# Four of the twelve modulation pieces of the next layer move into the router

### Which function is being tuned?

```python
def ada_mod(cvec, w_ada, b_ada, n):
    m = jax.nn.silu(cvec) @ w_ada[:, :n * D_MODEL] + b_ada[:n * D_MODEL]
    return jnp.split(m, n, axis=-1)

# one layer of the second block, for tokens (512) and context (256)
sh1, sc1, gt1, sh2, sc2, gt2 = ada_mod(c, w_ada[l], b_ada[l], 6)
hx = modulate(rms_norm(h_x, g_mix[l]), sh1, sc1)
u, gate, z, xbc, dt_raw = split_proj(hx @ p["w_in"])            # the projection
h_x = h_x + gt1 * mixer_output(u, gate, z, xs, bm, cm, dt, ...) # conv + state-space + w_out
h_x = h_x + gt2 * hier_moe(modulate(rms_norm(h_x, g_ffn[l]), sh2, sc2), p)  # router, 16 experts, top 2
```

### Which lines change?

Pieces 4 and 5 leave the `z` part of the projection. The state-space stage now computes pieces 4 to 7 in its first four steps (before: 6 to 11 in six steps). Pieces 8 to 11 are computed between the router's steps on TensorE. Their weights go into slots 2, 3, 1 and 0 when the decay rows and the output weights have left them, and the first experts' weights are loaded after these pieces. The bias add moves from the state-space stage to behind the second pair of experts, and TensorE's wait for it goes; the bank `ada_t` stays in `kept` until the same place.

```diff
@@ pe_ada_turn
             if n == NADA - 1:
-                kept.discard(bank_of["ada_t", l])
+                if l == 0:
+                    kept.discard(bank_of["ada_t", l])
@@ the places of the pieces in layer 0
         def ada_in2(l):
-            return ({0: 0, 1: 1, 2: 2, 3: 3}, {1: 4, 3: 5}) if l < LAYERS - 1 else ({}, {})
+            return {n: n for n in range(4)} if l < LAYERS - 1 else {}
         def ada_ssd(l):
-            return {n: 6 + n for n in range(6)} if l < LAYERS - 1 else {}
+            return {n: 4 + n for n in range(4)} if l < LAYERS - 1 else {}
@@ pe_in2, the z part (act_in2 loses its act_ada likewise)
-                pe_ada(l, ada_in2(l)[1], n)
+                pe_ada(l, {}, n)
@@ pe_ssd, after the last ydiag
                 pe_out2_first(l, xt[n])
-            PE.wait_ge(*at("ada_t", l, "drained"))
             pe_gate_rows(l, 16)
@@ dve_ssd
             dve_ydiag(l, ready)
-            if l < LAYERS - 1:
-                dve_ada_bias(l + 1)
@@ new
+        def pe_router_ada(l, n):
+            if l == LAYERS - 1:
+                return
+            if n > 8:
+                pe_ada_turn(l + 1, n - 1)
+            if n < NADA:
+                pe_ada_sum(l + 1, n)
+
+        def act_router_ada(l, n):
+            if l < LAYERS - 1:
+                act_ada_row(l + 1, n)
@@ pe_router
                 i.then_inc(*fill("logit_sum", l, which))
+            pe_router_ada(l, 8)
             ps = claim("logits", l)
...
             pe_gate_rows(l, 40)
+            pe_router_ada(l, 9)
             ps = claim("ranks", l)
...
             PE.matmul(ps[:, NE * n_t:NE * n_t + NE], ones, r["before"][:, n_t, :], start=True, stop=True).then_inc(*fill("ranks", l))
+            pe_router_ada(l, 10)
             for part_of, a, b in (("slots", 0, NE), ("extra_slots", NE, NSL)):
...
                 i.then_inc(*fill(part_of, l))
+                if part_of == "slots":
+                    pe_router_ada(l, 11)
+            pe_router_ada(l, 12)
@@ act_router: piece 8 after the copies of the logit sums, the others last
+            act_router_ada(l, 8)
             ACT.wait_ge(*at("group_dif", l))
...
             act_gate_rows(l, 40)
+            for n in range(9, NADA):
+                act_router_ada(l, n)
@@ pe_experts, dve_experts
+                if s == 2 and l < LAYERS - 1:
+                    kept.discard(bank_of["ada_t", l + 1])
...
                 if s == 2:
                     dve_places(l)
+                    if l < LAYERS - 1:
+                        dve_ada_bias(l + 1)
@@ slots and loads
-            ada_slot[1, n] = (2, 3)[n % 2] if n < 6 else (1, 0)[n % 2]
+            ada_slot[1, n] = (2, 3, 2, 3, 1, 0, 1, 0, 2, 3, 1, 0)[n]
@@ set_before_ssd: what the decay rows wait for
-            return ("ada_sum", l + 1, 4 + j) if l < LAYERS - 1 else met2(l, ("u", "xbc4")[j])
+            return ("ada_sum", l + 1, 2 + j) if l < LAYERS - 1 else met2(l, ("u", "xbc4")[j])
@@ sp_out2: the first 8 pieces here
-                for n in range(NADA):
+                for n in range(8):
@@ sp_experts
-            SP.wait_ge(*at(*last_ydiag(l)))
+            freed = [last_ydiag(l), last_ydiag(l), ("out2", l, 0, mts[l][-1]), ("out2", l, 1, mts[l][-1])]
+            if l < LAYERS - 1:
+                for n in range(8, NADA):
+                    SP.wait_ge(*at(*freed[n - 8]))
+                    sp_load(ada_slot[l + 1, n], ins["w_ada_2"][l + 1][:, n * 512:(n + 1) * 512], 512, "ada", l + 1, n)
+                    freed[n - 8] = ("ada_sum", l + 1, n)
+            SP.wait_ge(*at(*freed[0]))
             load_gu(0, None)
+            SP.wait_ge(*at(*freed[1]))
             load_dn(0, None)
             load_dn(1, None)
             for s in (1, 2):
-                SP.wait_ge(*at("out2", l, s - 1, mts[l][-1]))
+                SP.wait_ge(*at(*freed[s + 1]))
                 load_gu(s, None)
```

More of the change, by code:

```diff
@@ L956, in pe_in2 @@
                 pe_features(l, "xbc0", f)
-                pe_ada(l, ada_in2(l)[0], f)
+                pe_ada(l, ada_in2(l), f)
             PE.wait_ge(*at("w", "in2", l, "z"))
@@ L998, in act_in2 @@
                 act_chunks(l, [c])
-                act_ada(l, ada_in2(l)[0], c)
+                act_ada(l, ada_in2(l), c)
             act_ln_square(l, 0)
@@ L1005, in act_in2 @@
                 ACT.activation(zs[:, t, :], bank("z", l, t)[:], AF.Silu).then_inc(*drain("z", l, t))
-                act_ada(l, ada_in2(l)[1], n)
                 if n == 1:
```

### What did one profiled run look like?

One profiled execution on the slowest core, in us unless ns is written; L12 is line 12 of the kernel. 1 busy time (PEld: TensorE's weight loads), 2 busy tenths in 40 slices (PEclk: granted clock), 3 DMA queues, 4 the chain that ended last, 5 costly groups with the idle time before them and its releaser, 6 DMA issues.

```text
span 1716.8 us, 15468 instructions
## 1 busy us (share of the span) xinstructions
PE 1522.2 (89%) x5530; PEld 817.3 (48%) x5530; DVE 787.9 (46%) x1667; ACT 414.6 (24%) x970; POOL 199.9 (12%) x257
## 2 busy tenths in 40 slices
PE   5999999999999988999589999629999889599991
PEld 2446455446555445654344444224554654344440
DVE  2332255225996854623633322176946452423224
ACT  3122355231012356431200000052013821100001
POOL 2221000010000013211111110120000412111102
PEclk9999999999999998999789999859999899699996
DMA  7658300221114314602269999551102021399974
GB/s 279 200 178 313 123 1 1 77 99 49 61 65 155 112 49 147 235 11 74 98 237 361 360 360 346 195 202 49 49 0 85 14 98 62 129 316 363 362 274 173
DMA packets 159274, 273.07 MB, mean 159 GB/s; under 512 B 12869, under 2 KB 88277, under 8 KB 159189
## 3 DMA queue, kind: packets, MB, share of 16 engines
q1 hardware_dynamic: 143492, 217.30, 36.6%
q0 software_dynamic: 8064, 29.36, 4.7%
q10 hardware_dynamic: 7632, 25.31, 3.7%
HBM read 245.74 MB, written 26.21 MB: 158 GB/s over the span
## 4 chain that ended last, share of the span: by engine, by line
PE 80%; DVE 7%; ACT 6%; issue 3%; DMA 3%; POOL 1%; POOLq 0%; DVEq 0%; SPq 0%; ACTq 0%
PE psum L874 17%; PE psum L1984 14%; PE psum L371 14%; PE psum L2000 7%; PE psum L1640 6%; PE psum L630 4%; PE psum L288 2%; PE psum L1975 2%; ACT arena L1343 2%; PE psum L1613 1%; DMA arena<-expert_out,arena 1%; PE psum L614 1%; PE psum L299 1%; PE psum L592 1%; PE psum L1295 1%
## 5 line engine op out<-in xcount | busy, mean ns | idle before, releaser
L874 PE MATMUL psum<-arena 128*128 128x512 f32 (+1 forms) x864 | 297.9, 506 | 0.0
L371 PE MATMUL psum<-arena 128*128 128x512 f32 (+1 forms) x608 | 254.3, 574 | 2.3 <-DVE arena L684 1.2
L1984 PE MATMUL psum<-arena 128*128 128x512 f32 x576 | 251.7, 595 | 0.0
L874 PEld LDWEIGHTS psum<-arena 128*128 128x128 f32 x864 | 163.6, 190 | 134.5 <-issue 125.8
L371 PEld LDWEIGHTS psum<-arena 128*128 128x128 f32 x608 | 113.4, 190 | 135.9 <-issue 133.0
L1984 PEld LDWEIGHTS psum<-arena 128*128 128x128 f32 x576 | 110.2, 192 | 137.6 <-issue 137.6
L2000 PE MATMUL psum<-arena 128*128 128x512 f32 x288 | 131.0, 597 | 4.1 <-issue 3.0
L2024 ACT ACTIVATE arena<-psum 128x256 f32<-128x256 f32 x36 | 13.8, 384 | 421.6 <-PE psum L1984 421.6
L1640 PE MATMUL psum<-arena 128*128 128x512 f32 x256 | 111.6, 593 | 2.9 <-DVE arena L1562 2.0
L1059 DVE SCALAR_TENSOR_TENSOR arena<-arena 128x512 f32<-128x512 f32 x120 | 90.2, 752 | 4.3
L2000 PEld LDWEIGHTS psum<-arena 128*128 128x128 f32 x288 | 51.8, 190 | 59.9 <-issue 59.9
(11 more groups left out here) (308 smaller groups left out, 1885.6 us busy)
## 6 DMA issues: line engine op xcount, KB each, us to landing
arena<-in_w_ada SPq DMA_DIRECT2D x24, 2048.0 KB, 8.0
arena<-in_w_gate SPq DMA_DIRECT2D x36, 1024.0 KB, 6.0
arena<-in_w_up SPq DMA_DIRECT2D x36, 1024.0 KB, 9.7
arena<-in_w_down SPq DMA_DIRECT2D x36, 1024.0 KB, 10.8
arena<-in_w_in SPq DMA_DIRECT2D x16, 2048.0 KB, 8.7
expert_out<-arena ACTq DMA_DIRECT2D x36, 512.0 KB, 7.6
arena<-in_w_out SPq DMA_DIRECT2D x6, 2048.0 KB, 7.6
tokens<-arena ACTq DMA_DIRECT2D x10, 512.0 KB, 5.2
```

Of the source, the lines that this page charges most:

```text
L371: i = PE.matmul(ps[:, 0:width], xT[:, k, t * P:(t + 1) * P], w[:, k, cols:cols + width], start=k == 0, stop=k == KC - 1)
L874: i = PE.matmul(ps[:, 0:n], w[:, k, f * P:(f + 1) * P], hT[:, k, ts[0] * P:ts[0] * P + n], start=k == 0, stop=k == KC - 1)
L1984: i = PE.matmul(ps[:], gxT[s % 2][:, k, :], w_gu[s % 3][:, k, :], start=k == 0, stop=k == KC - 1)
```

### How long did it take before?

| what | value |
|---|---|
| time, median of 3 | 1716.57 us (1715.79 to 1719.47) |
| the profiled execution's own time | 1718.16 us |
| span of the profile | 1716.8 us |
| TensorE busy | 1522.2 us (89%) |
| VectorE, ScalarE, GpSimd busy | 787.9, 414.6, 199.9 us |
| granted clock of TensorE, whole span | 0.944 |
| `z` part of the projection, 585 to 617 us: TensorE busy, clock | 32.00 of 32 us, 1.00 |
| state-space steps, 641 to 717 us | 67.17 of 76 us, 0.91 |
| end of that stage, 717 to 745 us | 26.31 of 28 us, 0.94 |
| router, 834 to 869 us | 16.26 of 35 us, 0.60 |
| first experts, 869 to 1000 us | 130.65 of 131 us, 0.99 |

### What was predicted before the run?

Layer 0 was taken as bound by TensorE in the projection and by VectorE's small steps in the router. Terms: -5.3 - 2.8 + 1.0 + 1.9 + 0.9 - 0.5 = -4.8 us, so 1711.8 us, range 1707 to 1716.5.

### Faster or slower?

About level: a run takes 0.18% less time than it did.

| | kernel before | changed kernel |
|---|---|---|
| time, median of 20 runs each | 1718.53 us | 1715.45 us |
| lowest to highest | 1715.27 to 1722.12 | 1711.75 to 1718.22 |
| ratio, 95% interval | | 0.9982 [0.9974, 0.9989] |
| span of the profile | 1716.8 us | 1713.4 us |

A forecast was written before the change was run, and what follows sets the result against it.

The forecast's parts named there:

- The outcome I gave the best chance: Whole kernel: faster by over 0.2%, chance 0.64; within 0.2% had 0.25, slower by over 0.2% had 0.11.
- Two pieces in the projection, 5.3 us: Layer 0 projection: two sums of 1.85 us and turns of 0.79 us leave an unbroken TensorE run, all 5.3 us gained.
- Two sums fewer in the state-space steps give little: Layer 0 state-space steps: a chain of ScalarE and VectorE, so two TensorE sums fewer inside them give little.
- The end of that stage gives 2.5 to 3 us: State-space stage's end: last turn and bias add leave the path between last product and next outer product, 2.5 to 3 us.
- The bias wait: State-space stage's end: the outer product starts at 717.14, after the bias add L316; this wait goes with the change.
- The bank held until the experts costs 1 us: Gate rows: three banks left instead of four, so the fourth row waits for ScalarE, +1 us.
- Piece 8 ahead of the logits costs its sum, 1.9 us: Router: before the logits TensorE had no idle time, so piece 8 delays the whole VectorE chain, +1.9 us.
- Pieces 9, 10 and 11 fall into idle time: Router: piece 9 (2.9 us) fits idle 3.44 us, piece 10 idle 4.85 us, piece 11 a longer gap.
- The last turn costs 0.9 us: Router's end: the last turn stands on TensorE before the experts, +0.9 us.
- A busier TensorE gives 0.5 us: TensorE's clock: more work may keep it up, -0.5 us.
- First weights asked for later, but in time: First experts: their weights are loaded later, about 842 to 868, and expected in time.
- The strongest rival, 1719 us by slow pieces and late weights: Router: lower clock, pieces 8 to 10 outrun gaps by 6 us; late weights, gathers 5 us. Slower by over 0.2%: 0.11.

### Why was the prediction right in direction and within its range, and where a step failed?

The forecast was 4.8 us less, 1711.8 us. Measured were 3.1 us less, ratio 0.9982 [0.9974, 0.9989], 1715.45 us against 1718.53 us. The outcome I gave the best chance, faster by over 0.2%, was not reached by a little.

The time itself was missed by 3.65 us, of which 1.96 us come from the median of the kernel before, 1716.57 us when the forecast was made and 1718.53 us beside the changed kernel. That the sum came within 1.7 us is in part luck. The end of the state-space stage gave 2.3 us less than the 2.8 taken for it, while the projection and the state-space steps together gave 1.5 us more than forecast.

**Main cause.** The kernel is faster because two of the twelve pieces left the projection, where TensorE never waits: the stretch from the norm's square sums to the cumulative sums went from 44.55 to 38.66 us. With the sums, copies and turns of two pieces put back there (done a second time, all other places as changed, and the bank of the turned rows given back one pair of experts later), the kernel took 1718.75 us, ratio 1.0018 [1.0008, 1.0028] to the kernel before, so 6.2 us above the changed kernel by the ratios (3.4 us by the two profiled executions, with the projection 5.89 us longer). The rest of the change is a loss on balance, in the two profiled executions: router +2.8 us, a PSUM bank less +1.0 us, the two stretches of the state-space stage -1.4 us.

- *Two pieces in the projection, 5.3 us.* Right, a little small: 5.89 us. I had added a sum of 1.85 and a turn of 0.79 us for each piece. The other 0.6 us is in the z products themselves: five groups of 16 take 34.42 us in one run (610.70 - 576.28), and took 34.99 us broken up by the pieces (40.31 us from 576.55 to 616.86, less 2 x 1.85 for the sums and 2 x 0.81 for the turns). So a piece was worth 2.94 us.
- *Two sums fewer in the state-space steps give little.* Right: 0.95 us up to the last diagonal product, which ScalarE and VectorE time.
- *The end of that stage gives 2.5 to 3 us, as the last turn and the wait for the bias go.* **This step failed:** the stretch gave 0.46 us (23.31 instead of 23.77 us), and at most 2.1 us in the four other kernels with the same gap. The wait did go, but the pieces taken out of the last two steps left TensorE idle for 4.68 us ahead of the last diagonal product. The granted clock over the next 10.4 us was 0.58, so the diagonal product took 3.65 instead of 2.00 us and the next output products 5.33 instead of 4.77 us. With 16 unused products put into the gap, the same instructions ran at 1.00 in 6.2 us, the stretch took 19.75 instead of 23.31 us, and the kernel took 1713.97 us, ratio 0.9969 [0.9958, 0.9981], about 2 us less with more work. That interval overlaps the changed kernel's a little, and the faster stretch is the firmer evidence. I had treated removed work as worth zero at worst; here it had been keeping the clock at its upper level, 2.4 GHz (granted clock 1.00 from 700 to 712.3 us in the kernel before). The Trainium skill says the same of the default state ("TensorE: Matmul & The Clock Gate", section "What's actually happening"): "the default state is throttled, and activity releases the throttle." The two traces agree, 0.58 against 1.00 for the same 28 instructions. The trace of the kernel before already had the case: in layer 1, where no pieces stand in this stage, 4.71 us of idle time stand ahead of a diagonal product of 3.64 us.
- *The bias wait.* It was read as a fixed order, bias before outer product. It was a wait for a PSUM bank: with that bank held longer in the kernel before, and no piece moved, the outer product followed at once, with the bias add where it had been (one profiled run).
- *The bank held until the experts costs 1 us.* Right: 8.66 became 9.70 us, and 9.86 us in the kernel before with only that bank held.
- *Piece 8 ahead of the logits costs its sum, 1.9 us.* Right: the logits came 1.86 us later after the logit sums. With the router's pieces one place later that delay was gone, and the kernel took 1714.49 us, ratio 0.9968 [0.9957, 0.9979], about 2 us below the changed kernel, with intervals that overlap a little.
- *Pieces 9, 10 and 11 fall into idle time.* Right: 0.80, 2.12 and 5.63 us of idle time were left behind them, the last although the sum of piece 11 ran slow (3.50 us at a granted clock of 0.54).
- *The last turn costs 0.9 us.* Mis-sized: in its place after an idle stretch it ran at the lower clock, 1.2 GHz (granted clock 0.50), and took 1.85 us. With the pieces already one place later and this turn moved ahead of the extra slots' product as well, it took 1.05 us in idle time, and the stretch was 1.7 us shorter, but the first experts' products took 15.05 instead of 14.11 us; the time was no different (0.9970 against 0.9968).
- *A busier TensorE gives 0.5 us.* Not shown. From the logits to the extra slots' product the router took 24.75 us instead of 25.71, at a granted clock of 0.77 over the router instead of 0.60. But the kernel before with only the bank held, whose router has no pieces, took 24.73 us there as well, at 0.65. So the 0.96 us can be the spread from one execution to the next.
- *First weights asked for later, but in time.* Right: no wait stands before the first experts.
- *The strongest rival, 1719 us by slow pieces and late weights.* It did not come: piece 8's sum took 2.12 us, and those of pieces 9 and 10 took 1.92 and 1.93 us and fitted.

**Left open.** What the idle gap costs varies: the stage's end took 23.31 us in the changed kernel and 21.65, 21.72, 22.98 and 23.25 us in four kernels with a gap of 4.3 to 4.8 us in the same place. The Trainium skill ("TensorE: Matmul & The Clock Gate", section "What's actually happening") calls the number of matmuls that run at the lower clock at a kernel's start run-variable. These traces show such a spread behind a gap inside a kernel: in the same stretch of 10.4 us the granted clock was 0.58 in one kernel and 0.73 and 0.74 in two others. So a gap's price can't be told to better than 1 to 2 us from one trace. The router's +2.8 us has a spread as well: with the same router code three other kernels took 52.1 us from the logit sums to the first down product, not 53.33, and without pieces one took 49.65 us, not 50.55. The ratios also say nothing on whether the gains of the filled gap and of the router's new order add up; that was not tried together.

### What carries over to other kernels?

Price a removal by what is left in its place: where TensorE is bound, a piece is worth its full start-to-start time (2.94 us here), but where another engine sets the pace the removal buys idle time, and idle time can cost the clock of the products behind it. Look for the same stage without that work in the same trace: layer 1 showed the idle time here before anything was moved. When work moves into gaps, look at what stands right before a dependent chain (1.86 us for one sum ahead of the logits) and keep it free. A bank, once given back, is waited for by whoever claims it next, so release it only after its last reader has surely run, and look again at every claim when their number changes.

### What did the runs show of the hardware that was not expected?

- Sixteen unused products, 3.64 us of TensorE work in an idle gap of 4.68 us, took 3.56 us off the stretch behind them and put 1.52 us on the next. The kernel was 2.2 us faster by the ratios, whose intervals overlap a little.
- An idle gap of only 1.97 us, after small products, was followed by a slow stretch in the kernel before: 1.66 and 4.77 us for products that took 1.11 and 3.60 us in the run where the gap was absent.
- A release of one PSUM bank just before its reader had run cost 4.40 us of waiting and 2.35 us at a lower clock (16.25 instead of 13.90 us for the next products). The changed kernel has the same release and no such wait; two claims more moved the order of banks by two and brought it out.
